# The entry of the S5 layer: order of the transposes, the input scaling, two weight splits and the reload of the input rows

## The chip, the cores and the metric

The kernel runs on one core of a Trainium2 chip. The metric is device time in microseconds of one execution; the time before is the median of three runs. PE is TensorE, DVE is VectorE, ACT is ScalarE, POOL is GpSimd and SP is SyncE, which here only issues transfers. Each engine works through its own instructions in order; semaphores connect them.

## The reference, cut to what matters

A trunk of two layers over 256 frames of 2048 channels. Layer 0 is a recurrent and attention mixer with an MLP. Layer 1 is an S5 state space layer with a GLU projection, again with an MLP. The change lies where the MLP of layer 0 ends and the S5 layer begins:

```python
h = rmsnorm(x, mix_norm_o[j])
y = s5_grouped(h, s5_lam_re[j], ...)          # complex diagonal scan over the frames
g = jax.nn.gelu(y).astype(x.dtype) @ w_glu[j]
val, gate = jnp.split(g, 2, axis=-1)
x = x + val * jax.nn.sigmoid(gate)
```

All of `x` must be known before the normalization of layer 1, because `rmsnorm` needs the mean square of a frame over all 2048 channels.

## The kernel before, in words

**Weights.** Every weight is read as float32, 512 KB at a time, into one of four `raw` buffers by SP's queue. ACT writes a rounded high part `Wh` (`split`, L1159), DVE the rest `Wl = raw - Wh` (`split`, L1574). A load into a `raw` buffer waits until DVE has subtracted the earlier unit out of it (`lo_split`). PE multiplies with high and low parts.

**The end of layer 0's MLP.** Its last down projection runs in four column blocks of 512 channels (`token_block`, products at L680 to L682). DVE adds each finished block to the residual `xin` (`block_read`, L1669). While PE works on block b it also transposes the finished block b-1, by eight transposes of 128x128 (`turn_back`, L882), into two PSUM banks that `u_banks(b-1)` names. Block 3 is multiplied half by half; its transposes come after the last product.

**The S5 input.** ACT takes the transposed block out of PSUM in two steps of two chunks each (`scaled_input(i)`, i = 0 to 7, L1383), scaled by the norm's gain, into one of two buffers `uc`. `stored_input(i)` sends 256 KB from there to DRAM over ACT's queue. `scaled_input(i)` waits until the store of i-2 has landed, as they share a buffer. The rows are read back in another layout into `us` by `input_rows(i)` (L2357), on POOL's queue for all eight. The factor 1/rms (`rss`) is taken meanwhile: sums of squares on ACT (L1192), a diagonal on DVE (L1984, L1986), a product on PE into `sum_bank(3)`, which is bank 0 of `px` (L1046), a root on ACT (L1471), reciprocal and one Newton step on DVE (L1614 to L1621). DVE (block 0) and POOL (the others, `s5_input`) multiply `us` by it.

**The scan loop.** There are 16 blocks c of 128 channels. Each has parameters of 1 MB in one of six slots: its rows (256 KB, `load_rows`, L573) for the entry products `s5_in(c)` (L1019) on PE, and the rest (768 KB, `load_rest`, L579) for what follows. Slots 0 to 4 are filled before the entry; slot 5 lies over buffers of the normalization and is filled after `rss_ready`. For a block, DVE rotates (`s5_rotate`, L2003, L2004), POOL combines (`s5_turned`, L2375), DVE scans (L2012, the decay factors come from ACT's `s5_decay`, L1453, in bank 1 of `px`; the result goes to bank 3) and rotates back (L2017, L2018). POOL adds (`s5_unturned`, L2381), PE multiplies out (`s5_out(c)`, L1032, L1037), ACT takes the gelu (L1462), SP stores the result, and loads it back in frame order (`load_turned`, L598), ACT takes its high part (`s5_high`, L1467), POOL the low part (L2387). From c = 8 on PE also runs a piece of the GLU projection in each turn.

**The order written out by hand.** SP's queue issues the first eight GLU loads, `load_glu(0, 0)` to `load_glu(0, 7)`; number u waits for the subtraction of the unit four places before it, so number 7 waits for all four splits of `P_GLU`. Only behind it come slot 5, the rows of blocks 6 and 7, and then the loop over c, in which each result is stored and each slot refilled. On DVE `split(P_GLU, 2)` stands before `s5_rotate(0)` and `split(P_GLU, 3)` at c = 1 of the loop:

```python
for c in range(KC):
    if c == 1:
        split(P_GLU, 3)
    if c + 1 < KC:
        s5_rotate(c + 1)
    s5_scan(c)
```

On ACT the last two splits of `P_GLU` stand before `s5_decay(0)`. In ACT's loop turn c is `s5_decay(c + 2)`, which waits for scan c+1, then `s5_gelu(c)`, then from c = 3 `s5_high(c - 3)`. PE's order is `s5_in(0)`, `s5_in(1)`, and then per turn `s5_in(c + 1)`, `s5_out(c - 2)`.

Of the kernel before, what the change touches and what calls it, by code (L numbers as in the profile page):

```python
# [35 lines left out]
KC = D // P  # L36
# [16 lines left out]
TPC = 4  # L53
# [83 lines left out]
def trunk_kernel(nc, x, mix_norm_e, w_in_e, conv_w, conv_b, lru_wa, lru_ba, lru_wx, lru_bx, lru_lambda,  # L137
# [4 lines left out]
    with ctx:  # L142
# [118 lines left out]
        kd_shifted = sem("kd_shifted")  # L261
        u_stored = [sem(f"u_stored{s}") for s in range(2)]
        u_loaded = [sem(f"u_loaded{s}") for s in range(2)]
        y_stored = [sem(f"y_stored{s}") for s in range(2)]
        y_loaded = [sem(f"y_loaded{s}") for s in range(4)]
        out_stored = sem("out_stored")
# [159 lines left out]

        def u_banks(b):

            return ps[:, 2:4, :] if b == 3 else px[:, 2 * (b % 2):2 * (b % 2) + 2, :]

        def squares_of(j, c):

# [61 lines left out]
        def _(sp):  # L494
# [102 lines left out]
                    sp.wait_ge(a2_ready, 48 + c - 3)  # L597
                sp.dma_start(yt[:, c % 4, :], y_d[c]).then_inc(y_loaded[c % 4], 16)  # L598

            for u in range(2 * NU):  # L600
                load_glu(0, u)
            sp.wait_ge(rss_ready, 1)
            load_rows(NSLOT - 1)
            load_rest(NSLOT - 1)
            load_rows(NSLOT)
# [31 lines left out]
        def _(pe):  # L637
# [321 lines left out]
            def first_mlp(g0, a1_at, a1_unit, a2_at):  # L959

                def last_block(s):

                    if s == 1:
                        turn_back(3, out_banks(3), pair_read, P_MLP0)
                    if s == 2:
                        frame_sum(2, 2)

                def down_beside(q, b, u):

                    if u % NU == NU - 1:  # L970
                        prepare(q * 16 + 8 + 2 * b + u // NU)
                    if q == QTR - 1 and b and u == 1:
                        if b == 1:
                            pe.wait_ge(kx_ready, KC)
                        if b == 2:
                            pe.wait_ge(ct_ready, KC)
                        if b == 3:
                            pe.wait_ge(uc_ready, 2)
                        turn_back(b - 1, u_banks(b - 1), pair_read, q * 16 + (g0 + 8 + 2 * b))

                for q in range(QTR):
                    for j in range(8):
                        g = q * 16 + j + g0
                        freed = g - 1
                        if j == 0:
                            freed = g - 2 if q else P_OUT + 2
                        if q == 0 and j == 1:
                            freed = P_OUT + 4
                        pair(g, g % 2, A1, a1_ready, a1_at, a1_unit, freed=freed,
                             beside=last_block if q == 0 and j == 0 else None, form=3 if q and j == 0 else None)  # L990
                        if q < QTR - 1:
                            prepare(q * 16 + j)
                    for b in range(4):
                        g = q * 16 + (g0 + 8 + 2 * b)
                        token_block(g, block_banks(g0, b), q * 8 + a2_at, g - 2 if b else g - 1,
                                    by_halves=q == QTR - 1 and b == 3, beside=lambda u: down_beside(q, b, u))
# [41 lines left out]
                                      start=False, stop=(k == 1))  # L1038
                last.then_inc(s5_y, 1)

            turn_back(3, u_banks(3), pair_read, P_GLU)
            pe.wait_ge(uc_ready, 6)
            pe.wait_ge(diag_ready, 4)
            for h in range(2):
                n = NC4 // 2
                last = mm(sum_bank(3)[:, h * n:h * n + n], pos4[:, :], sq[:, h, 0:n], start=True, stop=True)  # L1046
            last.then_inc(rms_sum, 1)
            pe.wait_ge(rms_var, 3)

            def glu_products(j, u, h):  # L1050
# [92 lines left out]
        def _(act):  # L1143
# [250 lines left out]
            def first_mlp(g0):  # L1394

                def up(j, d, q, beside=None):
                    pair(q * 16 + j + g0, (g0 + d) % 2, beside=beside)
                    hid.wait(act)
                    c = (g0 + d) % 2
                    hi.inc(fn(A2[:, bass.ds(j * 2, 2), 0:L], cross[:, c], ACT.Copy))  # L1400

                def first_up(s):

                    if s == 0:
                        frame_squares(3, pair_read, P_MLP0 - 2, 1)
                        act.preload_act_table(ACT.Sqrt)
                    if s == 1:
                        operand_back(3, out_banks(3), G_FF0, 0)
                    if s == 2:
                        var.wait(act)  # L1410
                        root.inc(fn(rs[:, :], nv[:, :], ACT.Sqrt))

                def down_beside(q, n, s):

                    if q < QTR - 1:
                        prepare(q * 16 + 8 + n, s)
                    elif n >= 2 and s == 0 and n % 2 == 0:
                        frame_squares(n // 2 - 1, pair_read, q * 16 + (g0 + 8 + n - 2), 1)
                    elif n >= 2 and s in (1, 3) and n % 2 == 0:
                        i = n - 2 + s // 2  # L1420
                        scaled_input(i)
                        stored_input(i)

                for q in range(QTR - 1):
                    for j in range(8):
                        up(j, j % 2, q, beside=first_up if q == 0 and j == 0 else lambda s: prepare(q * 16 + j, s))
                    for n in range(8):
                        for s in range(NU):
                            split(q * 16 + (g0 + 9 + n), s)
                            down_beside(q, n, s)  # L1430
                double_pairs(act, 8, lambda j, d: up(j, d, QTR - 1), (hi, 2), (hid, 2))
                q = QTR - 1
                for n in range(7):
                    for s in range(NU):
                        split(q * 16 + (g0 + 9 + n), s)
                        down_beside(q, n, s)
                act.preload_act_table(ACT.Sqrt)
                frame_squares(3, pair_read, q * 16 + (g0 + 14), 1, halves=(0,))
                split(P_GLU, 0)
                split(P_GLU, 1)  # L1440
                frame_squares(3, pair_read, q * 16 + (g0 + 14), 1, halves=(1,))
                scaled_input(6)

            first_mlp(P_MLP0)

# [23 lines left out]

            var.wait(act)  # L1470
            root.inc(fn(rss[:, :], nv[:, 0:NC4], ACT.Sqrt))  # L1471
            scaled_input(7)
            stored_input(6)
            stored_input(7)
            split(P_GLU, 2)
            split(P_GLU, 3)
            act.preload_act_table(ACT.Gelu_apprx_tanh)
            s5_decay(0)
            s5_decay(1)
            for c in range(KC):  # L1480
                if c + 2 < KC:
                    s5_decay(c + 2)
                if c == KC - 2:
                    split(P_GLU + 1, 1)
                    split(P_GLU + 1, 2)
                if c == KC - 1:
                    split(P_GLU + 1, 3)
                s5_gelu(c)
                if c >= 3:
                    s5_high(c - 3)  # L1490
                if c == 10:
                    split(P_GLU + 1, 0)
# [65 lines left out]
        def _(dve):  # L1558
# [433 lines left out]
            dve.wait_ge(rss_ready, 1)  # L1992
            dve.wait_ge(u_loaded[0], 16)
            tt(us[:, 0], us[:, 0], rss[:, :].unsqueeze(1).to_broadcast([P, TPC, NC4]), ALU.mult).then_inc(us_first, 1)
            split(P_GLU, 2)

            def s5_rotate(c):

# [7 lines left out]
            def s5_scan(c):  # L2006

                dve.wait_ge(s5_z, c + 1)
                dve.wait_ge(s5_rho, c + 1)
                if c >= 1:  # L2010
                    dve.wait_ge(s5_p, c)
                nc.vector.tensor_tensor_scan(px[:, 3, :], px[:, 1, :], zb[:, c % 2].rearrange("p t k n -> p (t k n)"),  # L2012
                                             0.0, ALU.mult, ALU.add).then_inc(s5_g, 1)
                dve.wait_ge(s5_g, c + 1)
                if c >= 2:
                    dve.wait_ge(s5_y, c - 1)
                tt(pp[:, c % 2, 0, :, :, 1:NC4 + 1], g_bank(), cos_of(c), ALU.mult)  # L2017
                tt(pp[:, c % 2, 1, :, :, 1:NC4 + 1], g_bank(), sin_of(c), ALU.mult).then_inc(s5_p, 1)  # L2018
# [2 lines left out]
            dve.wait_ge(pp_zero, 1)  # L2021
            for c in range(KC):
                if c == 1:
                    split(P_GLU, 3)
                if c + 1 < KC:
                    s5_rotate(c + 1)
# [28 lines left out]
        def _(pool):  # L2055
# [302 lines left out]
                               u_d[2 * i:2 * i + 2].rearrange("c (t q) (j n) -> (q j) (c t) n", t=TPC, j=CT))\  # L2358
                    .then_inc(u_loaded[b], 16)

            for i in range(KC // 2 - 2):
                input_rows(i)

            def s5_input(c):

                i = c // 2
                pool.wait_ge(u_loaded[i % 2], 16 * (i // 2 + 1))
                tt(us[:, c], us[:, c], rss[:, :].unsqueeze(1).to_broadcast([P, TPC, NC4]), ALU.mult).then_inc(us_ready, 1)

            def s5_turned(c):  # L2370
# [19 lines left out]
            pool.wait_ge(rss_ready, 1)  # L2390
            for c in range(1, INPUTS_AHEAD):
                s5_input(c)
            input_rows(KC // 2 - 2)
            for c in range(KC):
                if c == 1:
                    input_rows(KC // 2 - 1)
                s5_turned(c)
                if c >= 1:
                    s5_unturned(c - 1)
# [36 lines left out]
```

## Time and profile before

| | us |
|---|---|
| median of 3 runs | 1994.78 (1992.68 to 1995.01) |
| the profiled execution, its own time | 1994.46 |
| span of its trace | 1992.7 |
| PE busy | 1955.5 (98% of the span) |
| DVE busy | 1257.0 (63%) |
| ACT busy | 906.1 (45%) |
| POOL busy | 647.2 (32%) |

The span runs from the first to the last instruction. The last product of layer 0 starts at 1039.53 us of the span; the stretch in question lies between there and about 1130 us. Matmul records overlap, so a busy PE is not a PE at its peak. Wait times are put down to the releaser that came last.

### The profile page before, as it was taken

To read this page: it belongs to the slowest core of one execution; us is meant where nothing else is said; L and a number is where in the kernel's file an instruction comes from. 1 tells how busy PE (TensorE), PEld (TensorE's weight loads), DVE (VectorE), ACT (ScalarE), POOL (GpSimd) and SP (SyncE) were. 2 spreads that over 40 slices of the span, in tenths; PEclk is the share of its full clock that TensorE was granted. 3 is DMA by queue.
4 is the path that set the end of the run, shared out by engine and by line. 5 is a ranking of instruction groups with operands and counts; after the bars stand their busy time and mean duration, and the time that the engine had idled before them with its cause. 6 is when DMAs were issued, how large, how long until landed. Compare 5 with 4: busy or idle time off the path is not lost.

```text
span 1992.7 us, 31567 instructions
## 1 busy us (share of the span) xinstructions
PE 1955.5 (98%) x11578; PEld 1651.4 (83%) x11578; DVE 1257.0 (63%) x1394; ACT 906.1 (45%) x1190; POOL 647.2 (32%) x858
## 2 busy tenths in 40 slices
PE   8999999999999999999997999999999999999999
PEld 7778788888888888888877888888888888888887
DVE  6886757755765576567549655576556556645654
ACT  6456655443444344344453544544344434434442
POOL 3483339787777788540009400000000000000000
PEclk9999999999999999999998999999999999999999
DMA  7544477666766666776788666655666666666654
GB/s 225 179 118 134 165 201 205 197 217 206 225 205 222 199 224 204 225 252 201 254 284 283 196 190 181 196 181 190 192 182 200 194 193 184 196 191 189 193 194 162
DMA packets 285583, 400.19 MB, mean 201 GB/s; under 512 B 23329, under 2 KB 185265, under 8 KB 283409
## 3 DMA queue, kind: packets, MB, share of 16 engines
q1 hardware_dynamic: 278032, 371.77, 59.5%
q0 software_dynamic: 5216, 24.52, 3.9%
q8 instruction: 93, 1.52, 0.3%
q10 hardware_dynamic: 2208, 2.11, 0.3%
q14 instruction: 34, 0.27, 0.0%
HBM read 371.87 MB, written 25.17 MB: 199 GB/s over the span
## 4 chain that ended last, share of the span: by engine, by line
PE 88%; DVE 5%; ACT 2%; POOL 1%; issue 1%; DMA 1%; SPq 0%; ACTq 0%; DVEq 0%; POOLq 0%
PE ps L728 25%; PE ps L729 12%; PE ps L680 12%; PE ps L682 12%; PE ps L681 12%; DVE Wl L1574 2%; PE px L1060 1%; PE px L1058 1%; PE px L1059 1%; PE ps L1058 1%; PE ps L1060 1%; PE ps L1059 1%; PE px L944 1%; ACT Wh L1159 1%; PE ps L665 1%
## 5 line engine op out<-in xcount | busy, mean ns | idle before, releaser
L1574 DVE TENSOR_TENSOR Wl<-raw,Wh 128x1024 fp32r<-128x1024 f32 x660 | 838.4, 1281 | 620.8 <-ACT Wh L1159 618.0
L1159 ACT ACTIVATE Wh<-raw 128x1024 fp32r<-128x1024 f32 x660 | 691.0, 1057 | 748.3 <-PE ps L682 379.4
L728 PE MATMUL ps<-A,Wh 128*128 128x512 f32 x2364 | 832.9, 397 | 3.7 <-DVE A L1661 2.1
L729 PE MATMUL ps<-A,Wl 128*128 128x256 f32 x2364 | 658.5, 279 | 0.0
L728 PEld LDWEIGHTS ps<-A,Wh 128*128 128x128 f32 x2364 | 444.3, 188 | 111.1 <-issue 4.7
L729 PEld LDWEIGHTS ps<-A,Wl 128*128 128x128 f32 x2364 | 445.4, 188 | 0.3
L680 PE MATMUL ps<-Wh,A 128*128 128x512 f32 x1024 | 399.8, 390 | 0.0
L682 PE MATMUL ps<-Wh,A 128*128 128x512 f32 x1024 | 398.5, 389 | 0.0
L681 PE MATMUL ps<-Wl,A 128*128 128x512 f32 x1024 | 398.4, 389 | 0.0
L682 PEld LDWEIGHTS ps<-Wh,A 128*128 128x128 f32 x1024 | 192.2, 188 | 40.3
L680 PEld LDWEIGHTS ps<-Wh,A 128*128 128x128 f32 x1024 | 192.2, 188 | 40.1
L681 PEld LDWEIGHTS ps<-Wl,A 128*128 128x128 f32 x1024 | 192.3, 188 | 39.2
L1905 DVE TENSOR_TENSOR A<-cross,A 128x512 f32 (+1 forms) x64 | 47.3, 739 | 58.3 <-ACT A L1528 33.2
L1400 ACT ACTIVATE A<-cross 128x512 fp32r<-128x512 f32 (+1 forms) x32 | 20.2, 632 | 106.6 <-DVE cross L1902 106.6
L1528 ACT ACTIVATE A<-cross 128x512 f32 (+1 forms) x32 | 20.2, 632 | 96.6 <-DVE cross L1902 96.6
L1648 DVE TENSOR_TENSOR cross<-ps,cross 128x512 f32<-128x512 f32 x75 | 51.2, 682 | 6.7 <-ACT cross L1164 6.5
L2357 POOL DMA_DIRECT2D us<-s_u x8 | 7.2, 896 | 142.2 <-DMA s_u<-uc 142.2
L1058 PE MATMUL ps<-Wh,A 128*128 128x512 f32 x128 | 51.1, 399 | 1.0 <-DVE Wl L1574 1.0
L2307 POOL TENSOR_TENSOR t<-cti,lamp 128x256 f32<-128x256 f32 x16 | 21.6, 1352 | 90.4 <-ACT cti L1354 90.4
L1669 DVE TENSOR_TENSOR xin<-ps,xin 128x512 f32<-128x512 f32 x68 | 43.7, 681 | 11.2 <-PE ps L682 11.2
L1902 DVE SCALAR_TENSOR_TENSOR cross<-cross 128x512 f32<-128x512 f32 x64 | 49.1, 768 | 2.2
L1058 PE MATMUL px<-Wh,A 128*128 128x512 f32 x128 | 50.0, 390 | 0.0
(377 smaller groups left out, 2033.3 us busy)
## 6 DMA issues: line engine op xcount, KB each, us to landing
raw<-in_w_up_dram SPq DMA_DIRECT2D x256, 512.0 KB, 3.9
raw<-in_w_down_dram SPq DMA_DIRECT2D x256, 512.0 KB, 4.0
raw<-in_w_glu_dram SPq DMA_DIRECT2D x64, 512.0 KB, 3.7
raw<-in_w_in_e_dram SPq DMA_DIRECT2D x52, 512.0 KB, 3.9
raw<-in_w_out_e_dram SPq DMA_DIRECT2D x32, 512.0 KB, 4.1
s_params<-stg POOLq DMA_DIRECT2D x16, 1024.0 KB, 6.1
slot<-s_params SPq DMA_DIRECT2D x12, 768.0 KB, 7.7
slot<-s_params SPq DMA_DIRECT2D x12, 256.0 KB, 7.5
```

Source lines behind the costliest of these rows:

```text
L680: mm(to, high, wide(Wh, u % NU)[:, c], start=(k == 0), stop=False)
L681: mm(to, high, wide(Wl, u % NU)[:, c], start=False, stop=False)
L682: last = mm(to, low, wide(Wh, u % NU)[:, c], start=False, stop=(k == KC - 1))
L728: mm(ps[:, b + t, :], Wh[:, s, c, cols], A[:, k, :], start=(n == 0), stop=False)
L729: last = mm(ps[:, b + t, 0:L], Wl[:, s, c, cols], A[:, k, 0:L], start=False, stop=(n == KC - 1))
L1058: mm(to, high, wide(Wh, u % NU)[:, c], start=(k == 0), stop=False)
L1159: fn(Wh[:, s], raw[:, s], ACT.Copy).then_inc(hi_split, 1)
L1574: tt(Wl[:, s], raw[:, s], Wh[:, s].bitcast(F32), ALU.subtract).then_inc(lo_split, 1)
L1648: tt(cross[:, d] if dest is None else dest, banks[:, :, 0:L], cross[:, d], ALU.add).then_inc(pair_read, 1)
L1669: tt(to, banks[:, h, :], to, ALU.add).then_inc(pair_read, 1)
L1902: stt(cross[:, c], cross[:, c], 0.0, cross[:, c], ALU.max, ALU.mult).then_inc(hid_ready, 1)
L1905: tt(A2[:, k, L:2 * L], cross[:, c], A2[:, k, 0:L].bitcast(F32), ALU.subtract).then_inc(a2_ready, 1)
```

## The change

- `u_banks`: block 2 now goes to banks 2 and 3 of `ps`, block 3 to banks 2 and 3 of `px` (before: block 2 to banks 0 and 1 of `px`, block 3 to banks 2 and 3 of `ps`).
- PE: the transposes of block 2 leave the last down block and come after the last product; those of block 3 come behind the sum product. The wait before the sum product asks for four scaled inputs in place of six.
- ACT: inputs 4 and 5 are no longer scaled beside the last down block. Input 4 is scaled before the root, 5 behind it, 6 and 7 behind the table load and `s5_decay(0)`. The stores of 6 and 7 come behind `s5_decay(1)`. `split(P_GLU, 2)` comes last ahead of the loop, `split(P_GLU, 3)` behind `s5_gelu(1)`.
- DVE: `split(P_GLU, 2)` goes to c = 1 of the loop, `split(P_GLU, 3)` to c = 3. The first scan also waits for all eight scaled inputs, since it writes bank 3 of `px`.
- SP and POOL: `input_rows` 4 to 7 go from POOL's queue to SP's, behind six GLU loads and `rss_ready`. GLU loads 6 and 7 come behind them, and slot 5 behind those.

```diff
         def u_banks(b):
-            return ps[:, 2:4, :] if b == 3 else px[:, 2 * (b % 2):2 * (b % 2) + 2, :]
+            return (px[:, 0:2, :], px[:, 2:4, :], ps[:, 2:4, :], px[:, 2:4, :])[b]
...
+            def input_rows(i):
+                b = i % 2
+                sp.wait_ge(u_stored[b], 16 * (i // 2 + 1))
+                if i >= 6:
+                    sp.wait_ge(late_loaded[b], 16 * (i // 2 - 2))
+                sp.dma_start(us[:, 2 * i:2 * i + 2].rearrange("p c t n -> p (c t) n"),
+                             u_d[2 * i:2 * i + 2].rearrange("c (t q) (j n) -> (q j) (c t) n", t=TPC, j=CT))\
+                    .then_inc(late_loaded[b], 16)
-            for u in range(2 * NU):
+            for u in range(2 * NU - 2):
                 load_glu(0, u)
             sp.wait_ge(rss_ready, 1)
+            for i in range(4, KC // 2):
+                input_rows(i)
+            load_glu(0, 2 * NU - 2)
+            load_glu(0, 2 * NU - 1)
             load_rows(NSLOT - 1)
             load_rest(NSLOT - 1)
...
-                    if q == QTR - 1 and b and u == 1:
+                    if q == QTR - 1 and 1 <= b <= 2 and u == 1:
...
-                        if b == 3:
-                            pe.wait_ge(uc_ready, 2)
...
-            turn_back(3, u_banks(3), pair_read, P_GLU)
-            pe.wait_ge(uc_ready, 6)
+            turn_back(2, u_banks(2), pair_read, P_GLU)
+            pe.wait_ge(uc_ready, 4)
             pe.wait_ge(diag_ready, 4)
             for h in range(2):
                 n = NC4 // 2
                 last = mm(sum_bank(3)[:, h * n:h * n + n], pos4[:, :], sq[:, h, 0:n], start=True, stop=True)
             last.then_inc(rms_sum, 1)
+            turn_back(3, u_banks(3), pair_read, P_GLU)
             pe.wait_ge(rms_var, 3)
...
-                    elif n >= 2 and s in (1, 3) and n % 2 == 0:
+                    elif 2 <= n <= 4 and s in (1, 3) and n % 2 == 0:
...
-                scaled_input(6)
+                scaled_input(4)
...
             root.inc(fn(rss[:, :], nv[:, 0:NC4], ACT.Sqrt))
+            scaled_input(5)
+            stored_input(4)
+            stored_input(5)
+            act.preload_act_table(ACT.Gelu_apprx_tanh)
+            s5_decay(0)
+            scaled_input(6)
             scaled_input(7)
+            s5_decay(1)
             stored_input(6)
             stored_input(7)
             split(P_GLU, 2)
-            split(P_GLU, 3)
-            act.preload_act_table(ACT.Gelu_apprx_tanh)
-            s5_decay(0)
-            s5_decay(1)
...
                 s5_gelu(c)
+                if c == 1:
+                    split(P_GLU, 3)
...
-            split(P_GLU, 2)
...
+                if c == 0:
+                    dve.wait_ge(uc_ready, 8)
...
                 if c == 1:
+                    split(P_GLU, 2)
+                if c == 3:
                     split(P_GLU, 3)
...
-            for i in range(KC // 2 - 2):
+            for i in range(KC // 2 - 4):
                 input_rows(i)
...
-            input_rows(KC // 2 - 2)
             for c in range(KC):
-                if c == 1:
-                    input_rows(KC // 2 - 1)
```

## Rows read from the trace of the kernel before

**Rows 1.** The page's chain by engine; the chain in order of time (start, us)

```profile
PE 88%; DVE 5%; ACT 2%; POOL 1%; issue 1%; DMA 1%; SPq 0%; ACTq 0%; DVEq 0%; POOLq 0%
...
1022.71 0.87 PE px L882 x8
```

**Rows 2.** Busy time by stretch: length, engines (instructions), granted clock, DMA share, GB/s

```profile
1020.00:1040.00 20.00, 19.92 (x92) 16.24 (x91) 8.97 (x10) 11.13 (x17) 1.77 (x2) 1.00 0.81 256
...
1043.00:1046.00 3.00, 0.52 (x10) 0.55 (x12) 2.24 (x8) 2.43 (x5) 1.00 (x2) 0.69 0.59 210
1046.00:1050.00 4.00, 4.00 (x80) 4.00 (x78) 3.08 (x5) 2.53 (x4) 3.63 (x3) 0.50 0.42 122
...
1070.00:1080.00 10.00, 6.94 (x215) 6.53 (x214) 9.93 (x15) 3.79 (x8) 9.54 (x11) 1.00 1.05 368
...
1085.00:1106.00 21.00, 21.00 (x460) 17.96 (x458) 19.41 (x27) 8.68 (x17) 18.51 (x19) 1.00 0.81 261
```

**Rows 3.** Timeline of DVE from 1050 to 1077 us: start, length, instruction, [idle before]

```profile
1050.46 1.22 DVE L2012 TENSOR_TENSOR_SCAN px<-px,zb 128x512 f32<-128x512 f32 x1
...
1052.92 3.66 DVE L1574 TENSOR_TENSOR Wl<-raw,Wh 128x1024 fp32r<-128x1024 f32 x1
1056.51 0.68 DVE L2003 TENSOR_TENSOR ab<-px,slot 128x512 f32<-128x512 f32 x1
...
1067.47 0.68 DVE L2003 TENSOR_TENSOR ab<-ps,slot_over_sums 128x512 f32<-128x512 f32 x1
...
1075.98 1.22 DVE L2012 TENSOR_TENSOR_SCAN px<-px,zb 128x512 f32<-128x512 f32 x1
```

**Rows 4.** Timeline of SP's queue from 1056 to 1067 us

```profile
1056.61 0.37 SPq L591 DMA_DIRECT2D raw<-in_w_glu_dram  x1
...
1057.53 0.43 SPq L579 DMA_DIRECT2D slot_over_sums<-s_params  x1
...
1059.87 0.37 SPq L609 DMA_DIRECT2D s_y_d<-yb  x1
...
1066.67 0.32 SPq L598 DMA_DIRECT2D yt<-s_y_d  x1
```

**Rows 5.** Timeline of PE from 1040 to 1065 us

```profile
1040.71 1.09 PE L882 MATMUL ps<-ident,xin 128*128 128x128 f32 x8 [0.79 <-DVE xin L1669]
1042.17 0.60 PE L1046 MATMUL px<-sq,pos 128*128 128x32 f32 x4 [0.37 <-DVE sq L1986]
1045.48 1.97 PE L1019 MATMUL px<-us,slot 64*64 64x64 f32 x32 [2.70 <-issue]
...
1061.56 0.48 PE L1032 MATMUL px<-us,slot 64*64 64x64 f32 x4 [2.48 <-POOL pp L2381]
...
1064.17 1.32 PE L1019 MATMUL ps<-us,slot_over_sums 64*64 64x64 f32 x32
```

**Rows 6.** Timeline of ACT from 1041 to 1075 us

```profile
1041.40 0.84 ACT L1383 ACTIVATE uc<-ps,pcol 128x256 f32<-128x256 f32 x2
...
1064.43 0.39 ACT L1462 ACTIVATE yb<-px 128x256 f32<-128x256 f32 x1 [1.23 <-PE px L1037]
...
1073.93 0.66 ACT L1467 ACTIVATE A<-yt 128x256 fp32r<-128x256 f32 x1 [2.35 <-DMA yt<-s_y_d]
1074.49 0.58 ACT L1453 ACTIVATE px<-rho 128x504 f32<-128x504 f32 x1
```

**Rows 7.** All stores `s_u<-uc`: us from issue to landing, by the tile's instructions

```profile
DMA to landing us min/median/max: 2.1/6.1/7.9
```

**Rows 8.** All low splits of L1574: ns min/median/max, first and last start

```profile
L1574 DVE TENSOR_TENSOR Wl<-raw,Wh x660: 1209/1226/3664, 8.9 to 1979.8; 128x1024 fp32r<-128x1024 f32 x165
```

**Rows 9.** Timeline of POOL from 1052 to 1056 us

```profile
1053.62 1.19 POOL L2381 TENSOR_TENSOR pp<-pp 128x512 f32<-128x512 f32 x1
1054.77 0.72 POOL L2368 TENSOR_TENSOR us<-us,rss 128x256 f32<-128x256 f32 x1
```

**Rows 10.** The load of slot 5's rest at 1057.53: KB, us from issue to landing

```profile
slot_over_sums<-s_params SPq DMA_DIRECT2D x1, 768.0 KB, 6.7
```

More of the change, by code:

```diff
@@ L263, in trunk_kernel @@
         u_loaded = [sem(f"u_loaded{s}") for s in range(2)]
+        late_loaded = [sem(f"late_loaded{s}") for s in range(2)]
         y_stored = [sem(f"y_stored{s}") for s in range(2)]
@@ L2366, in s5_input @@
                 i = c // 2
-                pool.wait_ge(u_loaded[i % 2], 16 * (i // 2 + 1))
+                if i < KC // 4:
+                    pool.wait_ge(u_loaded[i % 2], 16 * (i // 2 + 1))
+                else:
+                    pool.wait_ge(late_loaded[i % 2], 16 * (i // 2 - 1))
                 tt(us[:, c], us[:, c], rss[:, :].unsqueeze(1).to_broadcast([P, TPC, NC4]), ALU.mult).then_inc(us_ready, 1)
```

## The prediction

> **What bounds the kernel now.** I read the chain that ended last first: PE holds 88% of it [rows 1]. So a change in another engine's work counts only where PE is not the bound, and I looked for such a stretch with the busy times by stretch. Up to 1040 us PE is full, 19.92 us of 20, at granted clock 1.00, its upper level of 2.4 GHz; from 1043 to 1050 the clock falls to 0.69 and then 0.50, the lower level, behind a gap in PE's work; from 1070 to 1080 PE is busy 6.9 us of 10 while DVE is full and the transfer engines show 1.05 [rows 2]. The S5 entry and the first half of the scan loop are the stretch, and there DVE sets the pace: from the rotation at 1056.51 (block 2) to that at 1067.47 (block 5) three turns take 10.96 us, 3.65 each [rows 3]. Once each turn also has a piece of the GLU projection, PE takes over: from 1085 to 1106 it is busy 21.00 us of 21 [rows 2]. That is a fixed load per turn in program order, so a delay of the loop before it goes through to the end in full. The question is when each rotation can start, and two things decide it: DVE's own order, and the transfers of SP's queue, which are all tied to its GLU load 7. That load is issued at 1056.61, 0.1 us from the end of the subtraction that it waits for; slot 5's rest follows at 1057.53, the first result's store at 1059.87, its loading back at 1066.67 [rows 3, 4].
>
> **The change part by part.** Times below are of the same span.
>
> *Transposes.* Eight transposes leave the last down block, where PE is full: they stood on the chain with 0.87 us [rows 1]. They come back at the entry, where they fill part of the wait for the sums: the transposes there take 1.09 us from 1040.71, the sum product starts at 1042.17, 0.37 us after they end, and needs only DVE's diagonals [rows 5]. Those of block 3 follow the sum product (end 1042.77), beside root and Newton step, in a gap of 2.7 us [rows 5]. If that cover were gone they would cost 0.87 again. So all up to `rss` comes 0.87 earlier, and the first entry product at 1044.61 instead of 1045.48 [rows 5]. Gain: 0.87 us, if nothing else is late.
>
> *Scaled inputs.* Each takes 0.84 us [rows 6]. Number 4 lies where 6 lay, 5 where 7 lay. Numbers 6 and 7 need the buffers of 4 and 5, whose stores are issued at about 1042.3 and 1043.2 and land 2.1 to 7.9 us later [rows 7]. With 2.1, input 7 is ready at about 1046.8; with the median of 6.1, at 1050.1; with 7.9, at 1051.9. The first scan, which now waits for it, would otherwise start at 1049.6 (1050.46 less 0.87 [rows 3]). So this new wait costs 0, 0.5 or 2.3 us. I take 0: few transfers are left on the way in those microseconds, the share of the transfer engines between 1043 and 1050 being 0.59 and 0.42 [rows 2].
>
> *`split(P_GLU, 2)`.* DVE did it while it waited for the entry product, so its place was free; at c = 1 it lies in DVE's full loop. ACT can make the high part only behind `s5_decay(1)`, which waits for the first scan (end 1050.8), so it is ready at 1050.8 + 0.6 + 1.06 = 1052.5. DVE is free at 1052.05 (1052.92 less 0.87). The subtraction's price has two bounds: 1.21 us, the least of 660, and 3.66, the most, which is the very one that stood at this place [rows 8, 3]. In that row DVE ended 1.1 us after POOL's last instruction (1054.77 + 0.72 to 1056.58) [rows 9], as if it had waited for POOL. The Trainium skill says as much (GPSIMD Engine Reference, Key points): GpSimd shares its SBUF interfaces with VectorE and contends with DVE instructions that have two SBUF inputs, as this one has. By that rule a subtraction moved into the loop costs more than its 1.2 us; the sum below goes by the rows. POOL now has one sum (1.19) and one input (0.72) from 1052.15 on [rows 9], until 1054.06, and the issue of a load is gone from it; 1.1 us more gives an end at 1055.15. So block 2's rotation comes at 1055.15 instead of 1056.51, 1.4 us early, as the one split replaces the other. Bounds 1053.7 and 1056.2.
>
> *`split(P_GLU, 3)`.* This is the step that decides. ACT makes its high part behind `s5_gelu(1)`, which stands behind the product `s5_out(1)`, POOL's sum of block 1, and that block's rotating back. From 1055.15: one turn of DVE 3.65 gives 1058.80; POOL's sum with its start 1.3: 1060.1; `s5_out(1)` 2.61 us at a lowered clock, as from 1061.56 to 1064.17 [rows 5]: 1062.7; the gelu with its start 0.65 (1064.17 to 1064.82 [rows 5, 6]): 1063.4; the high part 1.06: 1064.4; the subtraction 1.21: 1065.6. DVE, free since 1062.5, idles for 2 us. So the four splits are complete at 1065.6 instead of 1056.58: 9.0 us later.
>
> *SP's queue.* GLU load 6 waits for split 2 and is needed late, at no cost. The eight half-microsecond issues of `input_rows` 4 to 7 lie in its waiting time; the scaling of blocks 8 and up needs them only from c = 3. But GLU load 7 waits for split 3, and all behind it moves by 9.0 us. Slot 5's rest took 6.7 us from its issue at 1057.53 [rows 4, 10], so it landed at 1064.2, 3.2 us before block 5's rotation at 1067.47 [rows 3]: that slack leaves 9.0 - 3.2 = 5.8 us of delay there. Tighter still is the path of the first result: stored at 1059.87, issued back at 1066.67 [rows 4], its high part on ACT at 1073.93, behind it on ACT the decay factors at 1074.49 for 0.58 [rows 6], and DVE's scan of block 6 at 1075.98 [rows 3]: slack 0.9. Before, the store waited for the gelu of block 0; now that is long done and the store follows directly behind the issues of slot 5 and of two blocks' rows, 2.4 us behind GLU load 7 instead of 3.26 (slot 5's rest is issued by 1057.96 [rows 4], then two issues of some 0.5 each), a gain of 0.9. The scan of block 6 is therefore late by 9.0 - 0.9 - 0.9 = 7.2 us.
>
> *POOL.* Two issues of loads, about 0.9 us each in its queue, leave it; where they stood it now waits for DVE. Nothing.
>
> **Sum.** The shift of block 6's scan already holds the 0.87 and the 1.4 of gain, as all was counted in absolute times. The profiled execution took 1994.46 for a span of 1992.7, and what lies around the span stays: 1994.46 + 7.2 = 2001.7. The median of the runs, 1994.78, is 0.3 higher, which I leave aside.
>
> **The rivals.**
>
> *The chain is shorter (0.13).* If PE's clock stays at its upper level through the entry, `s5_out(1)` takes about half of 2.61 and the first two entry products of 1.97 [rows 5] are shorter too: the splits are complete 2 us earlier, and the delay is about 5; with landings faster than rows 4 and 10 show, 2 to 4. 1996.5 to 1999.5. For it: the transposes now lie in the gap behind which the clock fell [rows 2]. Against it: the last gap ahead of the entry product is still nearly 2 us, and PE waits more, not less, between 1050 and 1070. The Trainium skill (TensorE: Matmul & The Clock Gate, on PE-mode transpose) says that transposes do not count as PE activity in the way products do; by that rule the clock would fall as before, and in the sum it does.
>
> *The new wait of the first scan decides (0.10).* Place: ACT stands at `scaled_input(6)` until the store of input 4 has landed, and behind it are `s5_decay(1)`, the stores 6 and 7 and both splits. From a landing of about 5.6 us on it is later than DVE; with 6.1 to 7.9 [rows 7] and a contended subtraction at c = 3 (3.66 in place of 1.2) the delay is 9 to 12: 2003.5 to 2006.5. Against it: the stores nearest in time ran in an emptier machine.
>
> *The late loads are hidden (0.07).* If slots or the result's way had more slack than I read, or the decay factors did not stand behind the high part, only DVE's path would count: 1.4 us early at block 2, and 3.1 us for split 3 at c = 3 (1062.5 to 1065.6), so +1.8 or, with the shorter chain, near 0. 1994 to 1996.5. Against it: the order of SP's queue and the slack of 3.2 us at slot 5.
>
> *Faster (0.04).* One mechanism: ACT's high part of split 3 is ready before DVE comes to it, so that DVE does both splits uncontended, while slot 5 lands in time. Place: DVE's turn c = 3. Gain 0.87 from the transposes and 1.4 to 2.4 from a subtraction of 1.2 in place of 3.66, against one split of 1.2 in a full loop that was free before: -1 to -2, 1992.5 to 1993.5. It decides only if split 3 is complete by about 1059.5 (1067.47 - 6.7 - 0.9 - 0.4), while block 1's gelu alone is not done before 1062. I see no way there but keep the chance for what I misread. A gain by PE's clock on top could reach 1990.
>
> *The edit does not do what it says (0.02).* If turning block 3 behind the sum product were late itself, input 6 would come later, which only feeds the second rival.
>
> **How the numbers follow.** The forecast, a late slot and a late first result with a delay of 4.5 to 9, has 0.64; the cases above the rest. About 0.2%, 4 us, is what a measurement of this kernel can tell from no change. The forecast and the second rival are slower by more than that (0.74), and of the first rival and the others a quarter (0.06), 0.80 in all. Faster by more than 4 us: 0.02. Within: 0.18. The time is that of the likeliest case, 2001.7. The range goes down to 1997.0, where the shorter chain lies, and up to 2005.0, into the second rival; the hidden loads, the gains and the worst landings are left out, some 0.18.
>
> **What the changed profile would show.** Right: the first entry product starts near 1044.6 and the first scan near 1049.6, waiting for no `uc`; GLU load 7 is issued near 1065.6, after a subtraction released by ACT; DVE's rotation of block 5 waits some 4 us for PE or for a transfer of slot 5, and that of block 6 starts near 1078; from there to the end all rows stand 7 us later. Wrong: GLU load 7 before 1061; a first scan later than 1050.5 (second rival); granted clock 1.00 between 1046 and 1050 (first rival); DVE back to back over c = 3 to 6 (late loads hidden).

## The result and the profile after

The changed kernel takes 2000.07 us (median of 8 runs, 1998.86 to 2003.92) against 1994.76 (8 runs, 1992.68 to 1997.58): 5.3 us more, a ratio of 1.0032 with a 95% interval of 1.0023 to 1.0041. The ratios given here are those on record with their intervals, not the quotients of the two medians (which would be 1.0027 here); by this interval the loss is 4.6 to 8.2 us. The time lies inside the range and is slower, as forecast; the single number, 2001.7, was 1.6 too high. The profiled execution took 2001.92, for a span of 2000.1.

A span holds drift from code that no change touches: in the two traces the first transposes of layer 0's last down projection start at 977.2 and 975.5 us, though the code up to there is the same. So I compare a stretch instead, from those transposes to the first ones inside GLU block 1 (line L882 before, L897 after):

```profile
L882 PE MATMUL px<-ident,xin x24: 270/272/273, 977.2 to 1023.3; 128*128 128x128 f32 x24
L882 PE MATMUL ps<-ident,xin x8: 270/272/273, 1166.1 to 1166.8; 128*128 128x128 f32 x8
```

```profile
L897 PE MATMUL px<-ident,xin x24: 270/272/307, 975.5 to 1040.8; 128*128 128x128 f32 x24
L897 PE MATMUL ps<-ident,xin x8: 270/272/273, 1173.5 to 1174.2; 128*128 128x128 f32 x8
```

The first fence is the kernel before, the second the kernel after; the columns are count, ns min/median/max, and the starts of the first and the last. The stretch grew from 188.9 to 198.0 us, by 9.1. The changed trace was a long execution of its kernel (1.9 us over its median), so of single times a microsecond or two is chance. To lay a time of the changed trace beside one of before, 1.7 us (977.2 - 975.5) are added to it.

The timeline of DVE in the changed kernel, start and length, with the idle time before and its releaser:

```profile
1047.73 1.22 DVE L2032 TENSOR_TENSOR_SCAN px<-px,zb 128x512 f32<-128x512 f32 x1
...
1051.07 1.55 DVE L1593 TENSOR_TENSOR Wl<-raw,Wh 128x1024 fp32r<-128x1024 f32 x1 [0.80 <-ACT Wh L1173]
1052.54 0.68 DVE L2021 TENSOR_TENSOR ab<-px,slot 128x512 f32<-128x512 f32 x1
...
1061.92 1.22 DVE L1593 TENSOR_TENSOR Wl<-raw,Wh 128x1024 fp32r<-128x1024 f32 x1 [1.98 <-ACT Wh L1173]
...
1071.67 0.69 DVE L2021 TENSOR_TENSOR ab<-ps,slot_over_sums 128x512 f32<-128x512 f32 x1 [4.87 <-PE ps L1032]
...
1076.73 0.69 DVE L2021 TENSOR_TENSOR ab<-px,slot 128x512 f32<-128x512 f32 x1 [1.28 <-issue]
...
1081.81 1.23 DVE L2032 TENSOR_TENSOR_SCAN px<-px,zb 128x512 f32<-128x512 f32 x1
```

These answer to [rows 3]. With the 1.7 added, the first scan starts at 1049.4 (before: 1050.46), block 2's rotation at 1054.3 (1056.51), so up to there the change wins 2.2 us. Then DVE waits 1.98 us for ACT ahead of split 3, and 4.87 us ahead of block 5's rotation, the first that needs slot 5. Block 6's scan starts at 1083.5 instead of 1075.98.

SP's queue in the changed kernel, which answers to [rows 4], and below it three of its transfers with the us from issue to landing:

```profile
1063.17 0.37 SPq L592 DMA_DIRECT2D raw<-in_w_glu_dram  x1
1063.59 0.47 SPq L574 DMA_DIRECT2D slot_over_sums<-s_params  x1
1064.10 0.43 SPq L580 DMA_DIRECT2D slot_over_sums<-s_params  x1
1064.57 1.02 SPq L574 DMA_DIRECT2D slot<-s_params  x2
1065.64 0.61 SPq L624 DMA_DIRECT2D s_y_d<-yb  x1
1066.29 1.26 SPq L580 DMA_DIRECT2D slot<-s_params  x1
...
1073.56 0.32 SPq L599 DMA_DIRECT2D yt<-s_y_d  x1
```

```profile
slot_over_sums<-s_params SPq DMA_DIRECT2D x1, 256.0 KB, 6.0
...
slot_over_sums<-s_params SPq DMA_DIRECT2D x1, 768.0 KB, 7.3
...
slot<-s_params SPq DMA_DIRECT2D x1, 768.0 KB, 10.4
```

GLU load 7 leaves directly behind the end of split 3's subtraction (0.03 us later, as before), but at 1063.17. Until then almost nothing moves:

```profile
1060.00:1064.00 4.00, 0.43 (x9) 0.24 (x6) 2.08 (x3) 1.41 (x2) 1.98 (x3) 0.50 0.01 2
```

This is a stretch of the changed kernel, columns as in [rows 2]: from 1060 to 1064 the transfer engines have a share of 0.01, while slot 5's loads wait their turn. Slot 5's rows land at 1063.59 + 6.0 = 1069.6, PE starts block 5's entry products then, at the lower clock (1.97 us), and DVE follows at 1071.67; slot 5's rest is in by 1071.4. Block 6's rest lands at 1066.29 + 10.4 = 1076.7, which is when block 6's rotation starts. The third path, on ACT:

```profile
1080.59 0.65 ACT L1481 ACTIVATE A<-yt 128x256 fp32r<-128x256 f32 x1 [2.39 <-DMA yt<-s_y_d]
1081.14 0.57 ACT L1467 ACTIVATE px<-rho 128x504 f32<-128x504 f32 x1
```

The first result, loaded back from 1073.56 on, lands for ACT at 1080.59; the decay factors are written behind it until 1081.71, and block 6's scan starts 0.1 us later. All three paths begin behind GLU load 7.

### The profile page after: what moved, and what is told of

Same layout as the page of the kernel before. It is cut to its first block, busy times and chain, and to the rows that moved or that the text cites. A ratio compares the mean times of both kernels' runs of the same rounds, so it can differ in the third digit from the quotient of the medians.

```text
span 2000.1 us, 31565 instructions
## 1 busy us (share of the span) xinstructions
PE 1953.3 (98%) x11578; PEld 1650.3 (83%) x11578; DVE 1253.8 (63%) x1394; ACT 905.7 (45%) x1190; POOL 641.7 (32%) x854
## 4 chain that ended last, share of the span: by engine, by line
PE 89%; DVE 6%; ACT 2%; issue 1%; DMA 1%; POOL 1%; ACTq 0%; SPq 0%; DVEq 0%; POOLq 0%
PE ps L743 25%; PE ps L744 12%; PE ps L695 12%; PE ps L697 12%; PE ps L696 12%; DVE Wl L1593 2%; PE px L1074 1%; PE px L1072 1%; PE px L1073 1%; PE ps L1072 1%; PE ps L1074 1%; PE ps L1073 1%; PE px L959 1%; ACT Wh L1173 1%; PE ps L680 1%
## 5 line engine op out<-in xcount | busy, mean ns | idle before, releaser
L695 PE MATMUL ps<-Wh,A 128*128 128x512 f32 x1024 | 399.7, 390 | 0.0
L697 PE MATMUL ps<-Wh,A 128*128 128x512 f32 x1024 | 398.5, 389 | 0.0
L1072 PE MATMUL ps<-Wh,A 128*128 128x512 f32 x128 | 51.1, 400 | 1.7 <-DVE Wl L1593 1.7
L1074 PE MATMUL ps<-Wh,A 128*128 128x512 f32 x128 | 49.9, 390 | 0.0
```

What stands on the lines that cost most here:

```text
L695: mm(to, high, wide(Wh, u % NU)[:, c], start=(k == 0), stop=False)
L697: last = mm(to, low, wide(Wh, u % NU)[:, c], start=False, stop=(k == KC - 1))
L1072: mm(to, high, wide(Wh, u % NU)[:, c], start=(k == 0), stop=False)
L1074: last = mm(to, low, wide(Wh, u % NU)[:, c], start=False, stop=(k == KC - 1))
```

## The experiments

Two sets (e1 to e4, and e5 with e6), each with its own runs of the kernel before on the same chip; the row of the changed kernel is the measurement above. "Stretch" is as above, from one trace, and the traces differ in luck: those of e1 and e5 are executions 2 us faster than their medians, those of e2 and e3 1.9 and 2.7 us slower. So the medians and ratios decide.

| kernel | median us | before beside it | ratio (95%) | stretch us |
|---|---|---|---|---|
| before | 1994.76 | | | 188.9 |
| changed | 2000.07 | 1994.76 | 1.0032 (1.0023 to 1.0041) | 198.0 |
| e1_load7_late | 1994.34 | 1994.66 | 0.9997 (0.9988 to 1.0005) | 188.9 |
| e2_split3_early | 1994.93 | 1994.66 | 1.0005 (0.9996 to 1.0013) | 192.6 |
| e3_split3_late_alone | 1999.74 | 1994.66 | 1.0027 (1.0017 to 1.0037) | 196.0 |
| e4_load7_late_on_before | 1992.61 | 1994.66 | 0.9997 (0.9988 to 1.0006) | 187.2 |
| e5_splits_in_pe_bound_part | 1991.15 | 1994.25 | 0.9988 (0.9979 to 0.9997) | 184.6 |
| e6_splits_in_pe_bound_part_on_before | 1993.71 | 1994.25 | 0.9996 (0.9987 to 1.0006) | 188.9 |

**GLU load 7 away from slot 5.** From the changed kernel:

```diff
             load_glu(0, 2 * NU - 2)
-            load_glu(0, 2 * NU - 1)
             load_rows(NSLOT - 1)
...
                 if c >= 1:
                     load_turned(c - 1)
+                if c == 8:
+                    load_glu(0, 2 * NU - 1)
```

> The changed kernel, with GLU load 7 alone taken out of its place ahead of slot 5 and put into SP's loop at c = 8; all splits and waits of the other engines stay. Theory T (the loss is the slot loads and the result path held behind GLU load 7, which waits for the late split 3): slot 5 is loaded from about 1053 us of the span instead of 1063.6, the idle 4.9 us of DVE ahead of block 5's rotation and the 1.3 us ahead of block 6's are gone, DVE runs back to back from block 4's rotation on. That rotation stood 1.0 us later than before once the common lead of 1.7 us is taken off, so the kernel should lie 0 to 1.5 us above the kernel before, some 5 us under the changed one. Rival R1 (the price is DVE's own: two subtractions in its full loop and the wait of 2 us for split 3): little changes, 4 to 6 us above before remain. Rival R2 (the input rows on SP's queue cost): 4 to 6 us remain too, and block 5's entry products still wait.

The loss is gone: 0.3 us under before in the median, where T had 0 to 1.5 above; by the ratio's interval it lies between 2.4 us under and 1.0 above. One line of SP's queue was moved, no other engine was touched. In its trace DVE still waits for ACT ahead of split 3 (0.96 us), and then nothing until the end of the DVE-bound part:

```profile
1059.32 1.48 DVE L1594 TENSOR_TENSOR Wl<-raw,Wh 128x1024 fp32r<-128x1024 f32 x1 [0.96 <-ACT Wh L1174]
1060.72 0.68 DVE L2022 TENSOR_TENSOR ab<-px,slot_last 128x512 f32<-128x512 f32 x1
...
1064.38 0.68 DVE L2022 TENSOR_TENSOR ab<-ps,slot_over_sums 128x512 f32<-128x512 f32 x1
...
1068.03 0.68 DVE L2022 TENSOR_TENSOR ab<-px,slot 128x512 f32<-128x512 f32 x1
```

The rotations of blocks 4, 5 and 6 follow 3.66 and 3.65 us apart. R1 and R2 had 4 to 6 us remain, and fall; the moved input rows, still on SP's queue here, cost nothing that shows.

**Split 3 earlier, SP's order left.** From the changed kernel:

```diff
             split(P_GLU, 2)
+            split(P_GLU, 3)
             for c in range(KC):
...
-                if c == 1:
-                    split(P_GLU, 3)
                 if c >= 3:
                     s5_high(c - 3)
...
-                if c == 3:
+                if c == 2:
                     split(P_GLU, 3)
```

> The changed kernel, with ACT's part of split 3 ahead of its loop, right behind split 2, and DVE's part at c = 2 instead of 3; SP's order stays as changed, so GLU load 7 still stands ahead of slot 5. Theory T: GLU load 7 leaves when split 3 is subtracted, at about 1057.5 us, or 1060 if POOL holds the subtraction up, instead of 1063.2; the slot and the result path come that much earlier, so the kernel lies 0 to 3 us above before. Rival R1 (DVE's own price): DVE still does both subtractions in its loop, only its wait of 2 us is gone: 2 us less than the changed kernel, 3 to 4 above before. Rival R2 (input rows on SP's queue): no change, 4 to 6 above before.

0.3 us above before in the median, inside T's 0 to 3 (R1 had 3 to 4), though 3.7 in the stretch of its one trace. GLU load 7 leaves at 1057.81 instead of 1063.17, and block 5's rotation waits 0.45 us instead of 4.87; block 6's still waits 1.43. So the gate can be opened from either side, by the splits or by the queue.

**The late split 3 alone, on the kernel before.**

```diff
 # ACT
             split(P_GLU, 2)
-            split(P_GLU, 3)
             act.preload_act_table(ACT.Gelu_apprx_tanh)
...
                 s5_gelu(c)
+                if c == 1:
+                    split(P_GLU, 3)
 # DVE
-                if c == 1:
+                if c == 3:
                     split(P_GLU, 3)
```

> The kernel before, with one part of the change alone: split 3 of the GLU weights on ACT behind the gelu of block 1 and on DVE at c = 3. Transposes, scaled inputs, input rows and split 2 stay as before. Theory T: block 2's rotation comes 3.6 us earlier as no subtraction stands there, but split 3 is complete only near 1063.5 us instead of 1056.6, SP's queue is held 6.9 us, and with a slack of 0.9 us and 0.9 us won at the first store the scan of block 6 is 5 us late: 4 to 6 us above before, nearly the whole loss of the change. Rival R1 (DVE's own price): one subtraction later in the same loop, plus a wait of some 2 us for ACT, against 2.4 us won as POOL no longer holds it: within 1 us of before. Rival R2: no loss.

5.1 us above before, inside the 4 to 6 and practically the whole loss of the change, with none of its other parts. Its DVE shows the same three signs as the changed kernel's:

```profile
1061.19 1.67 DVE L1575 TENSOR_TENSOR Wl<-raw,Wh 128x1024 fp32r<-128x1024 f32 x1 [0.76 <-ACT Wh L1159]
...
1070.79 0.69 DVE L2004 TENSOR_TENSOR ab<-ps,slot_over_sums 128x512 f32<-128x512 f32 x1 [4.27 <-PE ps L1019]
...
1075.46 0.69 DVE L2004 TENSOR_TENSOR ab<-px,slot 128x512 f32<-128x512 f32 x1 [0.75 <-issue]
```

**GLU load 7 late on the kernel before.** The edit of the first experiment, made to the kernel before (its first eight GLU loads become seven, the eighth stands at c = 8).

> The kernel before, with GLU load 7 alone moved into SP's loop at c = 8, as in the first run of this set. Slot 5 is then loaded from 1048 us on, 9 us earlier. Theory T: before, slot 5 and the first result had slack (3.2 and 0.9 us) and DVE ran back to back, so nothing changes: within 1 us of before; so what the same edit gives the changed kernel is the undoing of a held queue, and no gain that any kernel would have. Rival R3 (the transfers bound both kernels in the first half of the loop, as their share of 1.05 says): 1 to 3 us under before.

The median is 2.1 us lower, but the ratio is 0.9997 with an interval of 0.9988 to 1.0006 (2.4 us faster to 1.2 slower), so a gain is not shown. T (within 1 us) and R3 (1 to 3 us under) both have room in it: this run does not decide between them. DVE was back to back there before and stays so. What the edit gives the changed kernel, 5.6 us (5.3 above before, now 0.3 under), is more than twice even that median, so it is not a gain that any order of this loop would have.

**Both splits late, in the part that PE bounds.** From the changed kernel:

```diff
 # SP, behind rss_ready
-            for i in range(4, KC // 2):
-                input_rows(i)
-            load_glu(0, 2 * NU - 2)
-            load_glu(0, 2 * NU - 1)
             load_rows(NSLOT - 1)
             load_rest(NSLOT - 1)
+            input_rows(4)
+            input_rows(5)
             load_rows(NSLOT)
             load_rows(NSLOT + 1)
+            input_rows(6)
+            input_rows(7)
...
                     load_turned(c - 1)
+                if c in (9, 11):
+                    load_glu(0, 2 * NU - 2 + (c == 11))
 # ACT
             scaled_input(7)
+            split(P_GLU, 2)
+            split(P_GLU, 3)
             s5_decay(1)
             stored_input(6)
             stored_input(7)
-            split(P_GLU, 2)
...
-                if c == 1:
-                    split(P_GLU, 3)
 # DVE
-                if c == 1:
+                if c == 9:
                     split(P_GLU, 2)
-                if c == 3:
+                if c == 12:
                     split(P_GLU, 3)
```

> The changed kernel with its entry (transposes, scaled inputs, input rows on SP's queue) kept and three things moved: slot 5 is loaded first behind rss_ready; ACT makes both high parts ahead of its second decay, where it idled 3.6 us; DVE subtracts split 2 at c = 9 and split 3 at c = 12, where PE sets the pace and DVE idles 0.3 us per turn, and GLU loads 6 and 7 go into SP's loop at c = 9 and c = 11. Theory T (only what DVE does in its full loop and what SP's queue is held by counts): the stretch from block 0's scan to block 9's has no subtraction, which cost 3.66 us before, and the 0.87 us of the transposes is won: 3.5 to 4.5 us under before, near 1990.5. Rival R3 (the transfers, full from about 1060 on, or POOL with its 3.9 us in the turns with two inputs, set the pace once DVE is freed): at most 1 to 2 us under before.

1991.15 us, 3.1 under the kernel before beside it (ratio 0.9988, interval 0.9979 to 0.9997), which makes some 8.4 under the changed one: the lowest median of the study. It lies between T's 3.5 to 4.5 and R3's 1 to 2. Its twin shows what such a place can cost:

**The same on the kernel before, without the new entry.** DVE's two subtractions at c = 9 and c = 12, GLU loads 6 and 7 in SP's loop at c = 9 and c = 11; ACT and everything else ahead of the loop as before. So e5 and e6 differ in the entry, and also in where ACT makes the two high parts and in the input rows on SP's queue.

> The kernel before with DVE's subtractions of splits 2 and 3 at c = 9 and c = 12 and GLU loads 6 and 7 in SP's loop at c = 9 and c = 11; ACT's order, transposes, scaled inputs and input rows as before. So it differs from the first run of this set by the entry alone. Theory T: 2.5 to 3.7 us under before, as the 3.66 us are gone; it lies 0.9 us above the first run of this set, which is the price of the eight transposes. Rival R4 (the new entry is worth more, by PE's clock or by the wait of split 2 gone): 2 us or more between the two. Rival R3 (transfers or POOL): at most 1 us under before.

0.5 us under before (ratio 0.9996, interval 0.9987 to 1.0006), where T had 2.5 to 3.7. Here T missed, and the number is R3's (at most 1 us under). DVE does win the 3.66 us at c = 1, as its scans of blocks 0 to 8 follow at 3.65 us each, but in this trace the subtraction at c = 9 took longer than the one saved. The first row is DVE's, the others are POOL's in the same microseconds; then the same for e5:

```profile
1081.32 4.65 DVE L1576 TENSOR_TENSOR Wl<-raw,Wh 128x1024 fp32r<-128x1024 f32 x1
...
1080.89 1.31 POOL L2378 TENSOR_TENSOR zb<-ab 128x512 f32<-128x512 f32 x1
1082.12 1.22 POOL L2384 TENSOR_TENSOR pp<-pp 128x512 f32<-128x512 f32 x1
1083.27 0.77 POOL L2371 TENSOR_TENSOR us<-us,rss 128x256 f32<-128x256 f32 x1
1083.96 0.92 POOL L2390 TENSOR_TENSOR A<-yt,A 128x256 fp32r<-128x256 f32 x1
```

```profile
1079.03 1.95 DVE L1594 TENSOR_TENSOR Wl<-raw,Wh 128x1024 fp32r<-128x1024 f32 x1
...
1078.61 1.28 POOL L2401 TENSOR_TENSOR zb<-ab 128x512 f32<-128x512 f32 x1
1079.85 2.17 POOL L2407 TENSOR_TENSOR pp<-pp 128x512 f32<-128x512 f32 x1
```

In e6 POOL ran four instructions one behind the other and DVE ended 1.1 us after the last of them (1084.88 to 1085.97). In e5 the same subtraction at the same place took 1.95 us, and POOL's own sum was stretched from 1.2 to 2.17. The phase doesn't tell the two apart: in both DVE began 0.42 to 0.43 us behind the start of POOL's combining step, with POOL's next instruction due directly behind it. In e5 DVE came in after that one instruction, in e6 only after four; why is open, and so is how often other executions meet either. My view that c = 9 is a free place was also wrong in another way: with the entry and the first turns shorter, DVE reaches that part earlier, and scans still follow at 3.65 us around it. From 1090 to 1100 DVE is full (9.9 us of 10) in both, while PE is busy 8.0 us in e6 and 8.9 in e5, so DVE is the bound there too.

The two differ by 2.6 us in their medians, more than the 0.87 of the transposes and in number what R4 had (2 us or more). But 2.7 us of difference lie in that one subtraction (4.65 against 1.95, one trace each), so this pair doesn't measure the worth of the new entry by itself, and R4 stays open.

## Why the prediction was right

- *Transposes, 0.87 us won.* Right. Added to the 1.7 of drift, the first entry product starts at 1042.87 + 1.7 = 1044.6, as forecast, and the stretch's last down block is shorter by 0.9 (1040.7 - 977.2 against 1038.1 - 975.5). This is read from the one pair of traces; no run moved the transposes alone.
- *Scaled inputs, no cost.* Right: input 7 is in its buffer at 1045.35, 2.4 us ahead of the first scan. The second rival, in which this wait decides, did not come about. The stores' landing there was short, as taken.
- *Split 2, block 2's rotation 1.4 us early.* A little too careful: 2.2 us early, as the subtraction took 1.55 us from a start of 1051.07 and POOL's input beside it was stretched to 1.71; I had DVE wait for POOL's end.
- *Split 3 complete at 1065.6.* The mechanism held link by link: ACT behind the gelu of block 1, 2.8 us for `s5_out(1)` at the lower clock (1057.60 to 1060.43), DVE idle for 1.98 us. It came at 1063.1 + 1.7 = 1064.8, 0.8 early, for the reason of the item above. The first rival's sign was nearly there, granted clock 1.00 between 1046 and 1050: it was 0.94 (before: 0.50). But PE then waited again, and at `s5_out(1)` the clock was at its lower level; that link, and not the clock of the entry, is where the rival failed.
- *SP's queue, block 5 late by 5.8, block 6's scan by 7.2.* Measured 5.9 and 7.6. That this comes out so close is in part luck, as three things that I had not counted offset the earlier gate: slot 5's rest needed 7.3 us where I took 6.7; PE's entry products for block 5, which I had left out of this path, ran at the lower clock and ended at 1071.63, after the rest had landed; and the first result's store was followed by its loading back after 7.9 us (1065.64 to 1073.56) in place of 6.8 (1059.87 to 1066.67). Block 6's rest (10.4 us) is a further path of the same length that I did not name. A small slip: `input_rows` 4 to 7 are four issues of 0.36 us on SP's queue, not eight of half a microsecond; they cost nothing either way, as the last starts at 1051.8 and GLU load 6 can leave only at 1052.65.
- *What goes through.* In the profiled pair 7.5 us of difference in the executions' own times; in the medians 5.3. The forecast was made against one profiled execution and could not see that spread. Part of it goes with TensorE's clock: of the 33 executions of the kernel before in the first set, the nine with a mean granted clock of 0.997 took 1993.5 us on average, the eleven with 0.995 took 1995.4. I can't say which term is smaller in the shorter executions. One item in the changed trace isn't explained: PE had a gap of 0.70 us "issue" at 1100.7, in the part that it bounds, with nothing in the profile that it waited for.

The runs turn the argument into a measurement: the late split 3 alone costs 5.1 us (e3), and one moved load removes 5.6 (e1). The rival of hidden loads falls with both, that of DVE's own price with e1.

Of the rule that transposes don't count as activity of PE for its clock (the Trainium skill, TensorE: Matmul & The Clock Gate, on PE-mode transpose) the traces bear out no more than this: the granted clock from 1043 to 1046 was 0.51 and 0.53 in two traces with the new entry (the changed kernel, e2) and 1.00 in the other two (e1, e5), where the same instructions lie ahead of it. From 1046 to 1050 it was 0.50 to 0.61 in all four traces with the old entry, and 0.94, 0.92, 1.00 and 1.00 with the new one. The row of the changed kernel and that of e1, columns as in [rows 2]:

```profile
1043.00:1046.00 3.00, 3.00 (x61) 3.00 (x62) 1.24 (x2) 2.33 (x7) 1.04 (x2) 0.51 0.78 177
```

```profile
1043.00:1046.00 3.00, 2.46 (x79) 2.26 (x74) 2.48 (x4) 1.75 (x5) 1.62 (x2) 1.00 0.79 177
```

So filling the gap with transposes did not hold the clock for certain, and did not lose it for certain either. With the new entry the clock was higher between 1046 and 1050 in every trace, but no run filled the gap alone, so this is not shown to come from the transposes.

## What to carry to other kernels

When a step is moved later on one engine, follow what waits for it in the transfer queue, and then everything that stands behind that transfer in the same queue: here a load whose data ACT takes over 50 us later (1063.17 to 1121.48) held up slots needed at once. Put loads into an in-order queue by when their data is needed and when their buffer comes free, with the one whose buffer comes free last at the back. Before moving work into a "free" place, ask whether the engine is still not the bound there once the kernel ahead of it is shorter.

## What the runs showed of the hardware that was not expected

The same subtraction (128x1024, two inputs and the output in SBUF) took 1.2 us alone, 1.41 to 1.95 where it met one POOL instruction, and 3.66, 3.68 and 4.65 where it met a run of three or four. Wherever it began while POOL was in an instruction that its row shows by itself, DVE ended 1.1 us after the end of a POOL instruction, about its own time alone: in the 1.55 and 1.95 us cases of the one that was running, in the long cases of the last of the run. In the short cases POOL's next instruction was stretched instead (0.72 to 1.71, 1.2 to 2.17); in the long ones POOL kept its usual times. Where DVE began first, as at 1096.85 in e6, it took its usual 1.21 us and POOL's sum, begun 0.16 us later, took 2.12. That the two contend is what the Trainium skill says (GPSIMD Engine Reference, Key points); that the price can be nearly four times the instruction is what these rows add. What decides whether DVE comes in after one POOL instruction or after four is not shown: the same phase gave 1.95 us in e5 and 4.65 in e6. It was not tried by itself.
